# Second expert stage: weight slots that hold full rows of 2048 columns, and one activation chain per expert

### What does this kernel compute?

```python
def expert_block(rows, e):
    xb = xt[rows]                                   # the tokens of this expert
    hb = xb @ w1[e] + b1[e]                         # 1024 -> 2048
    g, u = hb[:, :1024], hb[:, 1024:]
    g = jnp.minimum(g, 7.0)
    u = jnp.clip(u, -7.0, 7.0)
    glu = g * jax.nn.sigmoid(g * 1.702)
    return ((u + 1.0) * glu) @ w2[e] + b2[e]        # 1024 -> 1024
# each row is weighted by its gate and added to its token
```

### What does the change do?

The slots of the first weight hold 256 rows with all 2048 columns instead of 1024 rows with 512. The products of an expert then build up all 2048 columns over four slots, in matmuls of 512 columns for every class (256 for the 64-row class before). The activation runs once per expert, after the fourth slot, over all columns, and the hidden rows are transposed and copied once. The next expert's gather now stands between the last product and the transposes, and the weighted addition of the outputs of the expert before is moved ahead of the activation on VectorE. The bodies for the three sizes stay. The first expert stage keeps its order.

```diff
         GS = take(1024)
+        SG = take(1024)
         US = take(1024)
-        SG = take(1024)
         ACC = take(2048).rearrange("p (t n) -> p t n", t=2)
         b1q = r_big[:, 0:1024].rearrange("p (b n) -> p b n", b=2)
         HIDT = r_big[:, 1024:3072].rearrange("p (b n) -> p b n", b=2)
+        HIDF = HID.rearrange("p b n -> p (b n)")
+        HTF = HIDT.rearrange("p b n -> p (b n)")
+        GSG = r_big[:, 7168:9216]
...
-            def expert2(slot, kind, e, half, wait):
+            def expert2(slot, part, e, wait):
                 sp.wait_ge(PD, wait)
-                if kind < 2:
-                    src = w1e[bass.ds(e * D, D), 1024 * kind + 512 * half:1024 * kind + 512 * half + 512]
-                    nk = KD
+                if part < 4:
+                    src, nk = w1e[bass.ds(e * D + 2 * P * part, 2 * P), :], 2
                 else:
-                    src = w2e[bass.ds(e * D + 512 * half, 512), :]
-                    nk = 4
+                    src, nk = w2e[bass.ds(e * D + 512 * (part - 4), 512), :], 4
                 dst = ring[:, slot * SLOT:(slot + 1) * SLOT].rearrange("p (t n) -> p t n", t=nk)
                 sp.dma_start(dst, src.rearrange("(t p) n -> p t n", p=P)).then_inc(slot_loaded[slot], 16)
 
             j = base_exp2
             b1e = a["exp_b1_2"][0].rearrange("e (q n) -> (e q) n", q=4)
-            parts2 = ((0, 0), (1, 0), (0, 1), (1, 1), (2, 0), (2, 1))
-
             def pair2(i, wait_of, first=False):
 
                 for k in range(12):
-                    kind, half = parts2[k % 6]
                     if k % 6 == 0 and not first:
 
                         sp.wait_ge(PD, wait_of(k))
                         sp.dma_start(b1q[0:97:32, k // 6], b1e[bass.ds(8 * i + 4 * (k // 6), 4), :])\
                             .then_inc(sem(f"b1_loaded{k // 6}"), 16)
-                    expert2((j + k) % RING, kind, 2 * i + k // 6, half, wait_of(k))
+                    expert2((j + k) % RING, k % 6, 2 * i + k // 6, wait_of(k))
 
...
+            def hidden_T2(e, w):
+
+                act.wait_ge(sem("hidden_turned2"), e + 1)
+                n = min(8 * w, 1024)
+                ins = s.copy(HTF[:, 0:n], ps[0][:, 0:n])
+                if w == T:
+                    ins = s.copy(HTF[:, 1024:2048], ps[1])
+                ins.then_inc(sem("hiddenT_ready2"), 1)
 
...
-                    for half in range(2):
-                        act.wait_ge(sem("gate_limited"), 2 * e + (1 + half))
-                        if half:
-                            act.wait_ge(sem("hidden_ready2"), 2 * e + 1)
-                        s.activation(SG[:, 0:4 * w], GS[:, 0:4 * w], ACT.Sigmoid, scale=1.702)\
-                            .then_inc(sem("sig_ready"), 1)
-                    turned(2, 0, e, w)
+                    rows, n = (P, 512) if w == H2 else (P, 1024)
+                    if w == T:
+                        act.wait_ge(sem("up_times_gate"), e + 1)
+                        ins = s.activation(GSG, GSG, ACT.Sigmoid, scale=1.702)
+                    else:
+                        act.wait_ge(sem("gate_limited"), e + 1)
+                        ins = s.activation(SG[0:rows, 0:n], GS[0:rows, 0:n], ACT.Sigmoid, scale=1.702)
+                    ins.then_inc(sem("sig_ready"), 1)
                     by_size(act, size_next, rows_of(2, e + 1))
-                    turned(2, 1, e, w)
+                    hidden_T2(e, w)
...
-            def hidden2(e, half, w):
-
-                n = 2 * e + half
-                pd = 6 * e + (base_pd2 + 2 * half + 1)
-                c = slice(0, 4 * w)
-                dve.wait_ge(PD, pd)
-                v.tensor_scalar(GS[:, c], ps[0][:, c], 7.0, None, ALU.min).then_inc(sem("gate_limited"), 1)
-                dve.wait_ge(PD, pd + 1)
-                v.tensor_scalar(US[:, c], ps[1][:, c], 7.0, -7.0, ALU.min, ALU.max).then_inc(up_free, 1)
-                dve.wait_ge(sem("gate_limited"), n + 1)
-                dve.wait_ge(up_free, n + 1)
-                v.scalar_tensor_tensor(out=US[:, c], in0=US[:, c], scalar=1.0, in1=GS[:, c], op0=ALU.add,
-                                       op1=ALU.mult).then_inc(sem("up_times_gate"), 1)
-                dve.wait_ge(sem("up_times_gate"), n + 1)
-                dve.wait_ge(sem("sig_ready"), n + 1)
-                v.tensor_tensor(out=HID[:, half, c], in0=US[:, c], in1=SG[:, c], op=ALU.mult)\
-                    .then_inc(sem("hidden_ready2"), 1)
+            def hidden2(e, w):
+
+                dve.wait_ge(PD, 6 * e + (base_pd2 + 4))
+                if w == T:
+                    for t in range(NT):
+                        ins = v.tensor_scalar(GSG[:, 1024 * t:1024 * t + 1024], ps[2 * t], 7.0, None, ALU.min)
+                    ins.then_inc(sem("gate_limited"), 1)
+                    for t in range(NT):
+                        ins = v.tensor_scalar(HID[:, t], ps[2 * t + 1], 7.0, -7.0, ALU.min, ALU.max)
+                    gate, up, sig, out = GSG, HIDF, GSG, HIDF
+                else:
+                    rows, n = (P, 512) if w == H2 else (P, 1024)
+                    gate, up, sig, out = [x[0:rows, 0:n] for x in (GS, US, SG, HIDF)]
+                    g_in, u_in = {H2: (ps[0][:, 0:512], ps[0][:, 512:1024]),
+                                  P: (ps[0], ps[1])}[w]
+                    v.tensor_scalar(gate, g_in, 7.0, None, ALU.min).then_inc(sem("gate_limited"), 1)
+                    ins = v.tensor_scalar(up, u_in, 7.0, -7.0, ALU.min, ALU.max)
+                ins.then_inc(up_free, 1)
+                dve.wait_ge(sem("gate_limited"), e + 1)
+                dve.wait_ge(up_free, e + 1)
+                v.scalar_tensor_tensor(out=up, in0=up, scalar=1.0, in1=gate, op0=ALU.add, op1=ALU.mult)\
+                    .then_inc(sem("up_times_gate"), 1)
+                dve.wait_ge(sem("up_times_gate"), e + 1)
+                dve.wait_ge(sem("sig_ready"), e + 1)
+                v.tensor_tensor(out=out, in0=up, in1=sig, op=ALU.mult).then_inc(sem("hidden_ready2"), 1)
 
             with looped(dve, 0, NE2 // 2) as i:
                 for k in range(2):
                     e = 2 * i + k
+                    add_outputs(2, e, ACC)
                     dve.wait_ge(PD, 6 * e + (base_pd2 + 1))
                     picks(2, e + 1, 1 - k)
-
-                    def body(w):
-                        hidden2(e, 0, w)
-                        dve.wait_ge(sem("hidden_ready2"), 2 * e + 1)
-                        add_outputs(2, e, ACC)
-                        hidden2(e, 1, w)
-
-                    by_size(dve, size_of(dve, e), body)
-                    dve.wait_ge(sem("hidden_ready2"), 2 * e + 2)
+                    by_size(dve, size_of(dve, e), lambda w: hidden2(e, w))
+                    dve.wait_ge(sem("hidden_ready2"), e + 1)
...
+            def up_parts(w):
+
+                x64, x128 = [lambda k, n=n: XG[:, k, 0:n] for n in (H2, P)]
+                if w == H2:
+                    return [(ps[0][H2 * (q % 2):H2 * (q % 2) + H2, 512 * (q // 2):512 * (q // 2) + 512], x64, q, H2)
+                            for q in range(4)]
+                if w == P:
+                    return [(ps[q // 2][:, 512 * (q % 2):512 * (q % 2) + 512], x128, q, P) for q in range(4)]
+                return [(ps[2 * t + q // 2][:, 512 * (q % 2):512 * (q % 2) + 512],
+                         lambda k, t=t: XT[:, k, P * t:P * t + P], q, P) for t in range(NT) for q in range(4)]
+
+            def up_slot(j, s_, load_value, size, e, buf):
+
+                pe.wait_ge(slot_loaded[(j + s_) % RING], load_value)
+
+                def rows_of_slot(w, n):
+
+                    w_ = ring[:, ((j + n) % RING) * SLOT:((j + n) % RING + 1) * SLOT].rearrange("p (t n) -> p t n", t=2)
+                    for k in range(2 * n, 2 * n + 2):
+                        for out, stat, q, rows in up_parts(w):
+                            ins = mm(out, stat(k), w_[:, k % 2, 512 * q:512 * q + 512], start=(k == 0), stop=False)
+                    if n == 3:
+                        for out, stat, q, rows in up_parts(w):
+                            ins = mm(out, ones[32 * q:32 * q + 1, 0:rows], b1q[32 * q:32 * q + 1, buf], start=False,
+                                     stop=True)
+                    ins.then_inc(PD, 1)
+
+                def body(w):
+                    if w == P and s_ == 0:
+                        pe.wait_ge(sem("pickT_ready2"), e + 1)
+                    if w == T and s_ == 1:
+                        pe.wait_ge(sem("outputs_added2"), e + 1)
+                        rows_of_slot(w, 0)
+                    rows_of_slot(w, s_)
+                    if w >= P and s_ == 3:
+                        pe.wait_ge(up_free, e + 1)
+
+                by_size(pe, size, body, skip=T if s_ == 0 else None)
+
+            def turn_hidden2(e, size):
+
+                def body(w):
+                    if w == T:
+                        pe.wait_ge(sem("xg_ready2"), e + 2)
+                    for c in range(8 * w // P):
```

(182 more changed lines are left out.)

### What did one profiled run look like?

The page is one execution under the profiler, slowest core; times in us unless marked ns, Lnnn a source line. Parts: engine busy times, 40 slices in busy tenths (PEclk is TensorE's granted clock), DMA queues, the critical chain, the costliest instruction groups (busy, mean ns, idle before and its releaser), DMA issues.

```text
span 2511.1 us, 32392 instructions
## 1 busy us (share of the span) xinstructions
PE 2247.6 (90%) x12228; PEld 1328.1 (53%) x12229; DVE 589.5 (23%) x1216; ACT 370.2 (15%) x718; POOL 6.5 (0%) x23
## 2 busy tenths in 40 slices
PE   7969877889998997788858999899999999999996
PEld 5655445556545686633335554445455555555553
DVE  2352512211222015500031212111221222222113
ACT  1032101121111014300011111101011111111111
POOL 1000000000000000000000000000000000000000
PEclk9989997999999976588877989999998999999998
DMA  8822253998966340022225999859799999999990
GB/s 289 317 101 82 86 201 120 327 356 312 325 224 233 102 150 19 1 100 100 100 78 198 393 363 345 312 202 380 270 386 381 339 393 376 393 383 393 384 370 18
DMA packets 272763, 621.67 MB, mean 248 GB/s; under 512 B 12200, under 2 KB 19026, under 8 KB 272510
## 3 DMA queue, kind: packets, MB, share of 16 engines
q1 hardware_dynamic: 272302, 616.95, 67.1%
q10 hardware_dynamic: 208, 0.67, 0.1%
HBM read 616.55 MB, written 1.05 MB: 246 GB/s over the span
## 4 chain that ended last, share of the span: by engine, by line
PE 87%; DVE 6%; issue 4%; ACT 3%; POOL 0%; ACTq 0%; DVEq 0%; POOLq 0%
PE pair L1616 26%; PE pair L1410 16%; PE pair L1652 10%; PE pair L1671 8%; PE pair L1397 6%; PE pair L1689 4%; PE pair L1621 3%; PE pair L1655 2%; PE pair L1459 2%; PE pair L1451 1%; PE pair L1825 1%; PE pair L1434 1%; PE pair L1422 1%; PE pair L1702 1%; PE pair L1414 1%
## 5 line engine op out<-in xcount | busy, mean ns | idle before, releaser
L1616 PE MATMUL pair<-ring,r_at 128*64 128x256 f32 (+1 forms) x4864 | 662.0, 402 | 53.2 <-issue 49.5
L1616 PEld LDWEIGHTS pair<-ring,r_at 128*64 128x64 f32 (+1 forms) x4864 | 385.6, 143 | 317.2 <-issue 177.2
L1652 PE MATMUL pair<-ring,r_big 128*64 128x512 f32 x1152 | 263.9, 609 | 0.0
L1410 PE MATMUL pair<-ring,x_T 128*128 128x512 f32 (+1 forms) x608 | 236.9, 545 | 2.5 <-ACT r_big L719 1.1
L1671 PE MATMUL pair<-r_big,r_mix 128*128 128x64 f32 (+1 forms) x1600 | 204.3, 290 | 23.1 <-DVE r_big L1338 11.4
L1671 PEld LDWEIGHTS pair<-r_big,r_mix 128*128 128x128 f32 x1600 | 197.8, 205 | 34.0 <-issue 33.2
L1173 DVE TENSOR_SCALAR r_big<-iota,rank 128x128 f32<-128x128 f32 x100 | 24.1, 283 | 752.0 <-PE pair L1621 577.0
L1410 PEld LDWEIGHTS pair<-ring,x_T 128*128 128x128 f32 x608 | 107.5, 190 | 125.0 <-issue 123.0
L1652 PEld LDWEIGHTS pair<-ring,r_big 128*64 128x64 f32 x1152 | 80.4, 140 | 151.2 <-issue 149.9
L1397 PE MATMUL pair<-x_T,ring 128*128 128x256 f32 x656 | 152.8, 391 | 7.8 <-DVEq L838 6.4
L1397 PEld LDWEIGHTS pair<-x_T,ring 128*128 128x128 f32 x656 | 125.9, 195 | 32.3 <-issue 8.0
(11 more groups left out here) (310 smaller groups left out, 1602.7 us busy)
## 6 DMA issues: line engine op xcount, KB each, us to landing
ring<-exp_w SPq DMA_DIRECT2D x192, 2048.0 KB, 12.5
ring<-w_in SPq DMA_DIRECT2D x24, 2048.0 KB, 9.2
ring<-w_gate SPq DMA_DIRECT2D x16, 2048.0 KB, 11.4
ring<-w_up SPq DMA_DIRECT2D x16, 2048.0 KB, 13.4
ring<-w_down SPq DMA_DIRECT2D x16, 2048.0 KB, 9.2
ring<-mod_w SPq DMA_DIRECT2D x12, 2048.0 KB, 13.5
ring<-w_out SPq DMA_DIRECT2D x4, 2048.0 KB, 8.0
ring<-w_branch SPq DMA_DIRECT2D x3, 2048.0 KB, 7.6
```

Of the source, the lines that this page charges most:

```text
L1410: ins = mm(out[:, t, 0:n], xT[:, k, P * t:P * t + P], w[:, k, c0:c0 + n], start=(k == 0), stop=(k == nk - 1 and bias is None))
L1616: ins = mm(out, stat(k), w_[:, k, c0:c0 + n], start=(k == 0), stop=(bias is None and k == KD - 1))
L1652: ins = mm(ps[2][H2 * h:H2 * h + H2, 0:512], hT[:, at:at + H2], cols, start=beg, stop=end)
```

### What were the times without the change?

| | |
|---|---|
| median of 3 runs | 2506.14 us (2503.34 to 2512.95) |
| profiled execution, its own time | 2512.87 us |
| its span | 2511.1 us |
| TensorE busy | 2247.6 us, 90% of the span |
| VectorE, ScalarE busy | 589.5 us, 370.2 us |
| mean granted TensorE clock | 0.916 of full speed |
| chain that ended last, by engine | PE 87%, DVE 6%, issue 4%, ACT 3% |
| of TensorE, 2000 to 2100 us | busy 93.55 us, granted clock 0.97, 385 GB/s read |
| of TensorE, 2100 to 2200 us | busy 99.18 us, granted clock 1.00, 390 GB/s read |

### Did it help?

Slower: a run takes 0.61% more time than it did.

The changed kernel took 2523.62 us in the median of six runs (2512.74 to 2529.68), the kernel before 2507.16 us in six (2501.97 to 2513.16): a ratio of 1.0061, 95% interval 1.0034 to 1.0088. Measured once more later, the ratio was 1.0107 (1.0058 to 1.0156). So the change made the program slower, by 15 to 27 us.

What follows compares the result with a forecast made beforehand. TensorE was taken to bound the second expert stage. 64-row experts at -8 us and 128-row experts at +14 gave +6, less perhaps 4 for easier fetching: 2508 us, no change, range 2474 to 2528.

Steps and rivals of the forecast that it cites:

- 128-row experts, +3.5 us each, +14 in all: Second expert stage, four 128-row experts: longer gather wait, copy, picks and transposes, less 1.5 us for cheaper products; +14 us.
- 64-row experts, -0.3 us each, -8 in all: Second expert stage, 28 64-row experts: cheaper products and biases, no clamp wait, but new idle before down products; -8 us.
- The pauses at the back edges stay: Second expert stage, back edges: pauses such as 4.38 us after four experts, explained by no slot wait, were expected to stay.
- the strongest way to the other side: Back edges: fewer matmul instructions and easier transfers remove most pauses and following clock dips, about 2475 us; faster had chance 0.32.
- The 4 us that the prediction took off for easier fetching behind the back edges: After the back edges: shorter code fetches more easily, perhaps 4 us less.
- The longer rows buy nothing directly: Expert weight transfers: weights land 12.5 us after issue (median), 19.9 at most, and a slot has over 20; no direct gain.
- The sum of +6 us less 4: Whole forecast: -8 us for 64-row and +14 for 128-row experts, less perhaps 4 for easier fetching, giving 2508 us.

### Why was the prediction right in its range, and what its sum missed?

The prediction was 2508 us, about no change, within 2474 to 2528; measured were 2523.6 us, 0.6% more than before. So the outcome came that had been given 0.26, slower, and not the one given 0.42, within 0.5%. **The main cause of the slowdown is TensorE's granted clock in the four 128-row experts.** The change makes the next expert's gather wait about 3.3 us for two clamps, and the gather then runs at 0.50 of full clock (7.08 us instead of 3.77), the transposes too (1.71), and part of the down products (16.65 us instead of 13.73). With matmuls that nobody reads put into that wait, the gather took 3.77 and the down products 13.99 us, and the ratio to the kernel before fell from 1.0061 to 0.9946, although the wait for VectorE was left in place. The four experts then took 220 us together, against 243 with the wait empty and 219.5 before the change. The Trainium skill (TensorE: Matmul & The Clock Gate, Part 1) says that half rate is the default state and that activity releases it; the 0.50 and the cure by useless work agree.

The whole measured difference is not explained by this. In two pairs of traces the program grew by 9.0 and 18.0 us, the expert stage by only 3.5 and 9.0 of them; 4.3 and 9.4 us were lost ahead of the stage, in work that the change leaves as it was, and the cause of that stays open.

Step by step:

- *128-row experts, +3.5 us each, +14 in all: the waits were right, and the step that failed is that the new wait was priced by its length alone.* The waits came about as worked out: the gather's wait grew by 2.4 us (2.3 said), the pause before the down products was 1.6 to 1.8 (1.2 said). Missed was the clock: 3.3 us in the gather, 0.8 in the transposes, 2.9 in the down products, 7 us in one expert, and 4.2 to 7.1 in each of the four when compared with the filled wait. The prediction had named the clock only behind the back edges, as something to win. On the other side the four biases took 1.11 us instead of 4.22, where the prediction gave back 1.5 us for all the products; with the wait filled an undisturbed expert grew by about 1 us (53.5 to 54.5) and not by 3.5. Measured for the change as it is: 18.5 and 19.4 us more for three of these experts in the two traces, 24 and 23 for the four.
- *64-row experts, -0.3 us each, -8 in all: right in sign, too small for the undisturbed expert.* That one fell by 1.1 us (30.6 to 29.5), because the four biases took 1.02 us and not the 1.75 assumed. (The prediction's own terms add up to -0.4 each, or -11, and not to -0.3.) Times 28 the measured gain would be 31 us; the two traces show 20 and 14, and more experts had a stretch of half clock in gather and down products (7 and 11 of 28, before 4 and 5). Filling the new pause of 0.93 us before the down products left long down products in one expert only, but the stage of the trace was no shorter for it (1148.3 us against 1148.8), so what this half clock costs the program is not shown.
- *The pauses at the back edges stay: right.* They came to 29 and 32 us before and 31 and 28 us after, though 4860 fewer instructions run. So the strongest way to the other side, that they would go, did not come. Of the 31 and 28 us, 3.6 are four waits of 0.9 for the turned picks ahead of the 128-row experts (0.8 said). The 4 us that the prediction took off for easier fetching behind the back edges are shown by no run: without those waits the pauses were shorter by 1.4 and 7.8 us, but over the six traces of the changed kernel and of its variants (with fillings, or the gather in a buffer of its own) they spread from 21 to 38 us.
- *The longer rows buy nothing directly: right as far as the traces go.* The median from issue to landing of the expert weights went from 12.5 to 11.8 us and the longest from 19.9 to 18.2. Whether a product ever waited for a slot, the traces don't name; the pauses stand where they stood before.
- *The sum of +6 us less 4:* inside the stage it came out near, +2 against 3.5 and 9.0 traced, by luck: the 128-row experts lost 24 and 23 us instead of 14, the 64-row ones won 20 and 14 instead of 8, and the two misses nearly cancelled. The measured time lies in the range, but not because its sum had the cause.

Moving the gather to a buffer of its own, so that it need not wait for the clamps, brought the gather back to full clock (3.79 us), but the ratio only to 0.9993: the idle time moved behind the gather, in two pieces of 1.7 us, and the clock fell in the down products (16.25 us).

### What carries over to other kernels?

Price a new wait of a few microseconds on TensorE not only by its length, but by what runs behind it: here 3.1 to 3.3 us idle cost another 4.2 to 7.1 us at half clock in each of four experts. The trace before showed that price behind its own pauses: after 5.18 us at a back edge, 16 products took 9.57 us instead of 7.06.

```profile
1624.51 5.18 issue
1629.69 9.57 PE pair L1616 x16
```

Where an activation chain is merged into one, look for work to stand beside it: in halves it was hidden behind the products of the other half. To tell a clock loss from a wait, fill the wait with matmuls that nobody reads; if the program gets faster, it was the clock. Then check in the traces where the time went: filling the pauses of the 64-row experts lowered the ratio by 0.004, and the traced stage was as long as before.

### What did the runs show of the hardware that was not expected?

- The clock also fell without a long rest. In 7 of 28 64-row experts the half clock begins inside the gather, with no idle time of TensorE just before it, and ahead of the pause of about 0.9 us. Such an expert in the chain after the change:

```profile
1392.71 1.02 PE pair L1687 x8
1393.73 4.89 PE pair L1748 x32
1398.62 0.85 PE pair L1709 x4
1399.47 0.85 issue
1400.32 10.03 PE pair L1727 x32
```

  The gather takes 4.89 us instead of 3.71 and the down products 10.03 instead of 7.09. The granted clock was 1.00 from 1388.0 to 1393.7 us and 0.74 over this gather. Filling the pause that follows made the stretch shorter: in the chain of waits the down products of all 28 sum to 199 us, against 215 and 225 in the two traces without it. Whether it also made it rarer is not shown: gathers above 4.4 us that no pause explains are 7 and 11 of 28 without filling, 4 with this filling, and 7 with the wait of the 128-row experts filled too. Why the clock falls there, no run tells.
- Four bias products, issued one after another, from rows that lie on partitions 0, 32, 64 and 96, each into its own columns, took 1.11 us together in a 128-row expert; issued singly between other products they had taken 1.05 us each. The Trainium skill (TensorEngine Tiling (Array Packing), Key Properties) says that different tiles can work in parallel, which fits.
